# A gated attention layer: the gates' projection in sixteen half visits of seven products, with partial sums stored between the halves

## What was changed

All 2048 gate columns now go through visits: eight of 256 columns, each in two halves of four pairs, so sixteen half visits (0 to 7 over the first four pairs, 8 to 15 over the others). Half visits 0, 1 and 8 are plain, the other thirteen use seven products for each pair. The first halves' sums go to a scratch tensor `gate_p` and are loaded back in the second halves. The sums of `h` are built for all eight pairs: in half visits 0 to 2, and again in 7 and 8 in the same buffers. In half visits 9 to 15 GpSimd makes the weight differences, in 2 to 7 VectorE does. The stores and loads of partials and gates are issued by SyncE between the weight loads; those of the memory inputs by GpSimd between its differences. What follows the query group `G_MQ` on VectorE (`post(G_MQ)`) stands at the first half visit, where it stood under the chunks of `G_GATE0`.

```diff
+NGV = 8
+GPV = CPG // 2
+NHV = 2 * NGV
+CH_MEM = CH_GATE + NHV * GPV
+NG = GPV
+GATE_PLAIN = (0, 1, NGV)
...
# SyncE
                 load_late(n)
+                visit, i = gate_unit(n - 2)
+                if i < 2 and 1 <= visit <= NGV:
+                    for q in ((0, 1), (2, 3))[i] if visit <= 2 else ((3, 0), (1, 2))[i]:
+                        store_partial(visit - 1, q)
+                if i in (1, 2) and NGV <= visit < NHV:
+                    load_partial(visit, i - 1)
+                if i == 3 and NGV + 1 <= visit < NHV:
+                    store_gates(visit - 1, 0)
+                if i == 0 and NGV + 2 <= visit:
+                    store_gates(visit - 2, 1)
...
# GpSimd
+            for n in range(CH_GATE, CH_MEM):
+                if gate_unit(n)[0] <= NGV:
+                    continue
+                parts = w_raw[:, n % RAW, 0:896].rearrange("p (i n) -> p i n", n=P)
+                t1, w22, w21, t2, t4 = (parts[:, i, :] for i in (0, 3, 4, 5, 6))
+                pool.wait_ge(w_loaded[n % RAW], 16 * (n // RAW + 1))
+                steps.did(g.tensor_tensor(parts[:, 0:3:2, :], parts[:, 2:4, :], parts[:, 1:3, :], ALU.subtract))
+                steps.settle()
+                steps.did(g.tensor_tensor(t2, w22, t1, ALU.subtract))
+                steps.settle()
+                g.tensor_tensor(t4, w21, t2, ALU.subtract).then_inc(z_made, 1)
...
# ScalarE
+            def gate_sigmoids(visit):
+                for half in range(2):
+                    act.wait_ge(g_y, 2 * (visit - NGV) + half + 1)
+                    if visit > NGV:
+                        act.wait_ge(*gate_store[visit - 1, half])
+                    a.activation(g_sigs[:, 2 * half:2 * half + 2, :], gate_y(visit)[:, 2 * half:2 * half + 2, :], ACT.Sigmoid
+                                 ).then_inc(g_sig_ready, 1)
...
# VectorE
+            def build(u):
+                j, x = u % GPV, x_tmp[u]
+                if u == 1:
+                    dve.wait_ge(t_stored, 16 * NPOST)
+                    dve.wait_ge(kr_saved, 16)
...
+                do(v.tensor_tensor(x[:], h_hi[:, 2 * u:2 * u + 2, :].bitcast(F32), h_lo[:, 2 * u:2 * u + 2, :].bitcast(F32),
+                                   ALU.add))
+                x11, x21, x12, x22 = (x[:, k, half * HALF:(half + 1) * HALF] for k in range(2) for half in range(2))
+                s1, s2, s4 = (gs[j][:, i, :] for i in range(3))
                 do(v.tensor_tensor(s1, x21, x22, ALU.add))
                 do(v.tensor_tensor(s2, s1, x11, ALU.subtract))
+                do(v.tensor_tensor(s4, x12, s2, ALU.subtract))
+                v.tensor_tensor(x12, x11, x21, ALU.subtract).then_inc(g_sums, 1)
...
             def gate_z(n):
-                if not is_gate(n) or gate_pair(n) >= NG:
+                if not by_products(gate_unit(n)[0]) or gate_unit(n)[0] > NGV:
                     return
...
-                do(v.tensor_tensor(t1, w12, w11, ALU.subtract))
-                steps.did(v.tensor_tensor(t2, w22, t1, ALU.subtract))
-                steps.did(v.tensor_tensor(w12, w22, w12, ALU.subtract))
+                do(v.tensor_tensor(parts[:, 0:3:2, :], parts[:, 2:4, :], parts[:, 1:3, :], ALU.subtract))
+                do(v.tensor_tensor(t2, w22, t1, ALU.subtract))
+                v.tensor_tensor(t4, w21, t2, ALU.subtract).then_inc(z_made, 1)
...
+            def gate_first(visit):
+                y = gate_y(visit)
+                dve.wait_ge(p1_kept, kept_before[visit] + 1)
+                dve.wait_ge(gp_loaded[visit % 2], 32 * ((visit - NGV) // 2 + 1))
+                gate_drain(visit, y[:, 0, :], P1, y[:, 0, :])
+                gate_drain(visit, g_part[:, 0, :], P6, g_part[:, 0, :])
+            def gate_second(visit):
+                at_, y = drained_before[visit], gate_y(visit)
+                a_, b_ = g_part[:, 0, :], g_part[:, 1, :]
+                dve.wait_ge(drained, at_ + D_P6)
+                gate_drain(visit, b_, P5, a_)
+                gate_drain(visit, a_, P7, a_)
+                dve.wait_ge(drained, at_ + D_P5)
+                steps.did(v.tensor_tensor(y[:, 1, :], b_, y[:, 1, :], ALU.add))
+                gate_drain(visit, b_, P7, b_)
+                gate_drain(visit, y[:, 0, :], P2, y[:, 0, :])
                 steps.settle()
+                gate_drain(visit, y[:, 1, :], P3, y[:, 1, :])
+            def gate_third(visit):
+                at_, y = drained_before[visit], gate_y(visit)
+                dve.wait_ge(drained, at_ + D_P7_AGAIN)
+                steps.did(v.tensor_tensor(y[:, 2, :], g_part[:, 0, :], y[:, 2, :], ALU.add))
+                v.tensor_tensor(y[:, 3, :], g_part[:, 1, :], y[:, 3, :], ALU.add).then_inc(drained, 1)
+                steps.settle()
+                gate_drain(visit, y[:, 2, :], P4, y[:, 2, :])
...
+            def gate_scales(visit):
...
+                for half in range(2):
...
+                    v.tensor_tensor(y[:, 2 * half:2 * half + 2, :], y[:, 2 * half:2 * half + 2, :],
+                                    rs_half(half).unsqueeze(1).to_broadcast([P, 2, HALF]), ALU.mult).then_inc(g_y, 1)
+            def gate_times(visit):
+                y = gate_y(visit)
+                for half in range(2):
+                    both = slice(2 * half, 2 * half + 2)
+                    dve.wait_ge(g_sig_ready, 2 * (visit - NGV) + half + 1)
+                    v.tensor_tensor(g_sigs[:, both, :], g_sigs[:, both, :], y[:, both, :], ALU.mult).then_inc(g_done, 1)
...
             low_kr(CH_KR)
+            low_kr(CH_KR + 1)
+            todo = post(G_MQ)
+            todo[0]()
             low(CH_GATE)
             for n in range(CH_GATE, CH_MEM):
                 visit, i = gate_unit(n)
+                if i == GPV - 1 and by_products(visit) and visit >= NGV:
+                    gate_first(visit)
+                if i == 0 and visit == NGV + 1:
+                    gate_plain(NGV)
                 low(n + 1)
+                if i == GPV - 1 and by_products(visit):
+                    if visit < NGV:
+                        partial_sums(visit)
+                    else:
+                        gate_second(visit)
+                if i == 0 and visit >= 1 and by_products(visit - 1):
+                    if visit <= NGV:
+                        partial_end(visit - 1)
+                    else:
+                        gate_third(visit - 1)
+                if n == CH_GATE:
+                    for step in todo[1:]:
+                        step()
+                if visit == 0 and i in (1, 2):
+                    build(i - 1)
...
+                if visit == NGV - 1 and i in (1, 2):
+                    build(3 + i)
+                if visit == NGV:
+                    if i < 2:
+                        build(6 + i)
...
+                if visit > NGV and i == 0:
+                    gate_scales(visit - 1)
+                if visit > NGV and i == 2:
+                    gate_times(visit - 1)
...
                 if n + 2 < CH_MEM:
                     gate_z(n + 2)
...
# TensorE
+                for p in gate_outputs(visit):
+                    ins = gate_product(n, p) if by_products(visit) else gate_block(n, p)
+                    if c == GPV - 1 and p != gate_outputs(visit)[-1]:
+                        ins.then_inc(summed, 1)
```

More of the change, by code:

```diff
@@ L423, in gate_pair, with by_products @@
         def gate_pair(n):
[L425 to L430, removed]
-        def gate_blocks_to(n):
[L434 to L442, removed]
+            visit, i = gate_unit(n)
+            return visit // NGV * GPV + i
+        def by_products(visit):
+            return visit not in GATE_PLAIN
@@ new lines, in gate_columns, with gate_outputs @@
+        def gate_columns(n):
+            return slice(0, 896) if by_products(gate_unit(n)[0]) else slice(P, 5 * P)
+        def gate_blocks_to(n):
+            return sum(by_products(gate_unit(m)[0]) for m in range(CH_GATE, n + 1))
+        def gate_outputs(visit):
+            return PRODUCTS if by_products(visit) else tuple(range(4))
+        kept_before, summed_before, drained_before = [0], [0], [0]
+        for visit in range(NHV):
+            kept, drains = (1, (7, 9)[visit // NGV]) if by_products(visit) else ((4, 0), (0, 4))[visit // NGV]
+            kept_before.append(kept_before[-1] + kept)
+            drained_before.append(drained_before[-1] + drains)
+            summed_before.append(summed_before[-1] + len(gate_outputs(visit)) - 1)
@@ new lines, in layer, with gate_summed, gate_freed @@
+        G_KEPT, O_SUMMED, O_DRAINED = kept_before[NHV], summed_before[NHV], drained_before[NHV]
+        def gate_summed(visit, p):
+            return summed_before[visit] + p + 1
+        GD_FIRST = {P6: 1, P5: 2, P7: 4, P2: 5, P3: 6, P4: 7}
+        GD_FIRST_STORED = (5, 6, 7, 3)
+        def gate_freed(visit, p):
+            if visit < NGV and (p == P1 or not by_products(visit)):
+                return p1_kept, kept_before[visit] + p + 1
+            if not by_products(visit):
```

(142 more changed lines are left out.)

458 lines of the change are left out of this document (215 added, 243 removed).

## The computation

```python
h = rms_norm(x, g_in)
proj = h @ w_in
(a_q, a_k, a_v, a_gate, b_cq, b_ckv, b_kr, b_gate, m_q, m_gate) = jnp.split(proj, points, axis=-1)
out_a = swa_sink_attention(qa, ka, va, a_sinks) * jax.nn.silu(a_gate)
out_b = mla_attention(qb_nope, qb_rope, kb_nope, kb_rope, vb) * jax.nn.silu(b_gate)
out_m = memory_cross_attention(qm, km, vm) * jax.nn.silu(m_gate)
mixed = jnp.concatenate([out_a, out_b, out_m], axis=-1)
return x + mixed @ w_o
```

## The kernel as it stood

| | before |
|---|---|
| median of 3 runs | 1448.75 us (1447.72 to 1449.73) |
| the profiled execution's own time | 1448.77 us |
| its span in the profile | 1446.5 us |
| TensorE matmul busy | 1416.9 us, 98%, 7026 instructions |
| VectorE busy | 848.2 us, 59%, 1271 instructions |
| ScalarE busy | 525.8 us, 36%, 932 instructions |
| GpSimd busy | 273.5 us, 19%, 300 instructions |
| DMA | 164.76 MB, mean 114 GB/s |
| chain that ended last | PE 83%, DVE 7%, ACT 6%, issue 2%, POOL 1%, DMA 1% |
| granted TensorE clock, mean | 0.997 |

### Profiler output for the unedited kernel

One profiled execution on the slowest core, in us unless ns is written; L12 is line 12 of the kernel. 1 busy time (PEld: TensorE's weight loads), 2 busy tenths in 40 slices (PEclk: granted clock), 3 DMA queues, 4 the chain that ended last, 5 costly groups with the idle time before them and its releaser, 6 DMA issues.

```text
span 1446.5 us, 18335 instructions
## 1 busy us (share of the span) xinstructions
PE 1416.9 (98%) x7026; PEld 1170.8 (81%) x7026; DVE 848.2 (59%) x1271; ACT 525.8 (36%) x932; POOL 273.5 (19%) x300
## 2 busy tenths in 40 slices
PE   9999999999999999999999999889999999999998
PEld 8888888888888877888888887756889788877887
DVE  3433241261534547654555958898788877796666
ACT  4560220313013222222224645797558522232221
POOL 1001000200201010000001114210002255454443
PEclk9999999999999999999999999999999999999999
DMA  9531231112121221222228622442003245554445
GB/s 348 233 107 59 102 103 57 43 44 101 58 101 58 102 81 58 80 80 81 70 62 333 198 77 77 110 142 85 1 26 100 66 167 168 175 167 153 158 158 166
DMA packets 66488, 164.76 MB, mean 114 GB/s; under 512 B 7504, under 2 KB 11600, under 8 KB 65136
## 3 DMA queue, kind: packets, MB, share of 16 engines
q1 hardware_dynamic: 55456, 119.04, 25.5%
q0 software_dynamic: 10816, 44.73, 8.5%
q10 hardware_dynamic: 144, 0.02, 0.0%
HBM read 126.53 MB, written 37.23 MB: 113 GB/s over the span
## 4 chain that ended last, share of the span: by engine, by line
PE 83%; DVE 7%; ACT 6%; issue 2%; POOL 1%; DMA 1%; ACTq 0%; DVEq 0%
PE ps L1950 24%; PE ps L1952 24%; PE ps L1951 24%; ACT a_p L1026 3%; PE ps L2240 2%; PE ps L2201 2%; PE ps L2221 1%; PE ps L2207 1%; DVE z_lo L1822 1%; PE ps L2246 1%; ACT b_pT L1045 1%; DVE ss L1644 1%; PE ps L2204 0%; DVE mixed_lo L1818 0%; DMA z<-in_w_out 0%
## 5 line engine op out<-in xcount | busy, mean ns | idle before, releaser
L771 ACT ACTIVATE w_hi<-w_raw 128x1024 fp32r<-128x1024 f32 (+2 forms) x97 | 89.9, 927 | 461.9 <-PE ps L1952 427.0
L1950 PE MATMUL ps<-w_hi,h_hi 128*128 128x512 f32 x640 | 249.0, 389 | 0.2 <-DVE h_lo L1210 0.2
L1951 PE MATMUL ps<-w_lo,h_hi 128*128 128x512 f32 x640 | 249.0, 389 | 0.0
L1952 PE MATMUL ps<-w_hi,h_lo 128*128 128x512 f32 x640 | 249.0, 389 | 0.0
L1192 DVE TENSOR_TENSOR w_lo<-w_raw,w_hi 128x1024 fp32r<-128x1024 f32 x47 | 57.6, 1225 | 281.8 <-ACT w_hi L771 281.6
L1950 PE MATMUL ps<-h_hi,w_hi 128*128 128x512 f32 x416 | 162.4, 390 | 0.5 <-DVE w_rlo L1184 0.5
L1951 PE MATMUL ps<-h_lo,w_hi 128*128 128x512 f32 x416 | 161.9, 389 | 0.0
L1950 PEld LDWEIGHTS ps<-w_hi,h_hi 128*128 128x128 f32 x640 | 120.1, 188 | 25.5 <-issue 0.4
L1952 PEld LDWEIGHTS ps<-w_hi,h_lo 128*128 128x128 f32 x640 | 120.1, 188 | 24.9
L1951 PEld LDWEIGHTS ps<-w_lo,h_hi 128*128 128x128 f32 x640 | 120.1, 188 | 24.8
L1108 ACT ACTIVATE z_hi<-z 128x896 fp32r<-128x896 f32 x64 | 61.1, 954 | 217.5 <-POOL z L752 177.3
(11 more groups left out here) (336 smaller groups left out, 2801.2 us busy)
## 6 DMA issues: line engine op xcount, KB each, us to landing
w_raw<-in_w SPq DMA_DIRECT2D x65, 512.0 KB, 3.5
z<-in_w_out SPq DMA_DIRECT2D x64, 256.0 KB, 2.6
w_raw<-in_w_gate SPq DMA_DIRECT2D x48, 256.0 KB, 2.6
x_nat<-in_x POOLq DMA_DIRECT2D x8, 1024.0 KB, 8.4
gate_s<-gy POOLq DMA_DIRECT2D x32, 256.0 KB, 2.8
xq<-in_xT SPq DMA_DIRECT2D x32, 256.0 KB, 3.4
y_s<-xq SPq DMA_DIRECT2D x32, 256.0 KB, 2.1
xq<-y_s SPq DMA_DIRECT2D x32, 256.0 KB, 3.4
```

The costliest lines, as they stand in the source:

```text
L771: a.activation(w_hi[:, n % SPLIT, 0:wide], w_raw[:, n % RAW, 0:wide], ACT.Copy).then_inc(hi_ready, 1)
L1950: mm(out, a_hi, b_hi, start=start, stop=False)
L1951: mm(out, a_hi, b_lo, start=False, stop=False)
L1952: return mm(out, a_lo, b_hi, start=False, stop=stop)
```

## On the chip

Slower: a run takes 0.93% more time than it did.

The kernel became slower: 1462.24 us (1461.63 to 1462.92, six runs) against 1448.24 us (1447.35 to 1451.62, six runs), ratio 1.0093 with a 95% interval of 1.0080 to 1.0106. The profiled execution took 1462.85 us, its span is 1461.0 us, 14.5 us more than before.

What follows compares the result with a forecast made beforehand. TensorE was taken to bound this stretch: 1448.75 us less 19.0 for 84 matmuls plus 12 of waits gave 1441.75, set to 1440 us for uncounted slack. The range was 1430 to 1454 us, eight times in ten.

Steps and rivals of the forecast that it cites:

- The sum: Whole kernel: 1448.75 us less 19.0 us of matmuls plus 12 us of waits, 1441.75 us.
- 12 us of waits: TensorE's expected losses: 7 us over seven half visits, 3 us in visits 0 to 2, 2 us in 7 to 9.
- its 7: Seven half visits with gating: the last low part in VectorE's in-order queue comes about 1 us late in each, 7 us.
- its 5: Half visits with builds: 3 us lost in 0 to 2 and 2 us in 7 to 9.
- 84 matmuls less are worth 19.0 us: Gates: 1380 matmuls instead of 1464, at 0.226 us each, all on the path that sets the end, if TensorE stays fed.
- VectorE has 16.8 us of work in a half visit of 19.0 us: Visits 10 to 15: low parts 4.4, drains and adds 7.5, scaling and gating 4.9 us; 88% full, fits on average.
- way to the other side: Visits 9 to 15: GpSimd's late differences cost each of 28 units 1 us, 1461 us; slower outcomes overall got 0.17.
- Builds and the query group's passes cost 3 + 2 us: Visits 0 to 2 and 7 to 9: VectorE needs some 8 us between low parts against about 7 us of lead.
- Some of the waits will be absorbed: Whole kernel: slack not counted takes up some of the waits, so 1440 us instead of 1441.75.

Runs made afterwards that it cites:

- both of VectorE's reliefs: The changed kernel with builds from the high parts alone and scaling and gating of half visits 8 to 14 on 8 columns; 1444.23 us, ratio 0.9951.

## Looking back

### Why the prediction was wrong

The forecast was 1440 us, 8.75 us faster; the change is 14 us slower. The cause of the outcome: the low parts of the weights reach TensorE late, because of work that the change put on VectorE and GpSimd in front of them. The gates' 1380 matmuls lost 31.8 us to it, 3.2 of them at a lower clock behind two of the waits, against 19.1 us of matmuls saved. With the passes of scaling and gating taken down to 8 columns 12.6 us came back, with the builds' widest pass taken out 8.8 us, with both 20.6 us, and then the kernel took 0.9951 of the time before. The sum had 12 us of waits and came to 1441.75 us, 20.5 us too low: half visits 9 to 15 lost 11.5 us more than its 7, those with builds 7.8 us more than its 5, and the memory projection 2.1 us that it did not have; the kernel before had lost 1.4 us in this stretch itself.

- *84 matmuls less are worth 19.0 us.* Right: 6942 matmuls instead of 7026, 0.227 us apart.
- *VectorE has 16.8 us of work in a half visit of 19.0 us, and the row of drains, scaling and low parts costs 1 us in each of seven half visits, 7 us.* The work was sized right (65.3 us in four half visits, 16.3 each), the cost was not: half visits 9 to 15 lost 18.5 us. The step that failed is that the 7 us took GpSimd's differences to be on time; their lateness stood only as the way to the other side. One of 128 columns takes 0.46 us while VectorE drains PSUM and 1.3 us while VectorE multiplies two SBUF tensors, and three of them up to 4.9 us instead of 1.7. With the differences cut to 8 columns the loss of these half visits fell from 18.5 to 8.5 us (4.9 of them in 14 and 15), with VectorE still busy for 79% in half visits 10 to 13. The two engines' work counts together: with the differences whole and VectorE's scaling and gating cut to 8 columns it fell to 7.3 us. The Trainium skill's "GPSIMD Engine Reference", section 8 (Key points), states that GpSimd shares its SBUF interfaces with VectorE and contends with VectorE's instructions that have two SBUF inputs; the trace agrees, and it shows what the contention costs VectorE, 1.62 us for its product instead of 1.22.
- *How the lateness reaches TensorE*, which the forecast did not ask. It was passed on through two queues that keep their order: high part, copy of the accumulator, drains, low part. With only the copy put ahead of the high part, and all work kept, the kernel took 1457.99 us (4.8 us off, by the ratios), and the waits at the head of half visits 10 to 15 were gone with the differences as slow as ever.
- *Builds and the query group's passes cost 3 + 2 us.* The right mechanism, mis-sized: 7.5 us in half visits 0 to 3 and 5.3 us in 7 and 8. From one low part to the next, with a build between them, are 8.2 us where a unit (a quarter of a half visit) lasts 4.77 us. That is about as forecast, but most builds come in neighbouring units, so there is no lead left for the second; in half visit 0 the query group's two passes of 4.4 us precede the first. The second build there also waited 1.96 us for the query group's store, which the sum left out; without it, an estimate from the trace, all but some 0.2 us of the 2.2 us wait ahead of half visit 1 would have gone. The clock came on top. After the 2.0 us wait in half visit 7 eight matmuls started up to 0.43 us apart (granted clock 0.51, the 1.2 GHz level), 1.6 us more; the same happened in half visit 14 behind a wait of 3.2 us (granted clock 0.56), 1.6 us, and at the head of the memory projection (0.54), 1.7 us.
- *Some of the waits will be absorbed* (1.75 us off the sum). Nothing of that shows; the loss grew instead. Half visits 14 and 15 lost 9.4 us, where the memory inputs' parts stand in the same queues and the first low part of the memory projection came 2.9 us late behind the drains of the last half visit; the memory projection lost another 2.1 us, most of it to the lower clock behind that wait. The sum had no term for either.
- *The strongest way to the other side, 1461 us, if the differences come late and each of 28 units loses 1 us.* The engine was right; that the time came within 1.3 us was luck: 10 units of the 28 waited, up to 3.2 us, and 12.8 of the 31.8 us were lost in half visits 0 to 3, 7 and 8.
- The added transfers were not at fault: with the partial sums' stores and loads cut from 512 to 16 columns the kernel took 1463.03 us. Nor were the weight loads of half visits 9 to 15: each was issued 0.03 us after its slot came free, and they landed 2.86 us later in the median, against 2.79 in half visits 4 to 6, which lost only 0.5 us.

What stays open: how the 10.6 us that came back with small differences divide between GpSimd's earlier end and VectorE's faster passes. Half visits 14 and 15 were not taken apart by a run of their own: with both of VectorE's reliefs they still lost 6.0 us. The query group's passes and its store in half visit 0 were not taken out either.

### What to carry to other kernels

Before matmuls are traded for vector work, lay out each in-order queue between two deadlines of TensorE, with two long pieces in neighbouring units, instead of summing work by stretch: VectorE was 81% busy and TensorE lost 9 us in 104. Work given to GpSimd beside VectorE's passes over two SBUF tensors is to be priced at the duration that it has there: here three differences took up to 4.9 us instead of 1.7. Where a late piece is fetched by one engine and handed on by another, first put what doesn't need it ahead of it; that took no work away here and gave 4.8 us.

### What the runs showed of the hardware

GpSimd and VectorE slow one another, and the trace shows how. Of the change's 56 GpSimd subtractions of 128 columns, 26 start while VectorE runs a pass with both inputs in SBUF. Each of these ends 0.31 to 0.33 us after that VectorE pass ends, however long it still had to run, and so takes 0.52 to 1.86 us. The other 30 take 0.46 or 0.47 us. So GpSimd here loses the rest of the pass that it meets, and not a fixed share of its speed. (Once, with the copy of the accumulator put ahead, such a subtraction took 2.5 us.) With no such pass beside it a subtraction of 8 columns takes 0.20 us, so a good part of the 0.46 us is a fixed cost.

The clock after a wait, windows of the change in half visit 7, behind the 2.0 us wait:

```profile
620.70:624.10 3.40, 3.40 (x10) 2.66 (x9) 3.26 (x5) 0.42 (x1) 0.00 (x0) 0.51 0.00 0
624.50:626.00 1.50, 1.50 (x8) 1.24 (x7) 1.47 (x4) 1.40 (x1) 0.00 (x0) 1.00 0.00 0
```

The granted clock was 0.51 and then 1.00 again; matmuls started 0.43 us apart and then 0.227 us. A drop did not follow every such wait: with the partial sums' transfers cut the same wait in half visit 7 had no drop behind it. Ahead of half visit 1 that run waited 2.4 us and had a drop, the run with scaling and gating cut waited 2.4 us there without one, and so did the change after 2.2 us. The runs do not show what decides it. The Trainium skill's "TensorE: Matmul & The Clock Gate", Part 1, gives 1.2 and 2.4 GHz as the two levels of the clock gate; the granted clocks of 0.51 and 1.00 agree with that.
